# A 192-byte shift of the split weights in their ring slots, for the units whose weights are stationary

## The edit

The slots of `w_hi` and `w_lo` become 1088 elements long (4352 bytes) instead of 1024 (4096 bytes). In a column-form unit, the split weights start 48 elements (192 bytes) behind the slot's beginning; in a row-form unit, at its beginning. `w_raw` stays as it was. To make room in SBUF, `vec1`, `hn` and the arena shrink or move, some tiles of the arena are placed elsewhere, two small steps of GpSimd (the `c_bias` zeros and the load of `l_up`) come later, and the alignment asked for most large tensors is 256 bytes instead of 512.

```diff
+SHIFT = {'rows': 0, 'wide': 48, 'pair': 48, 'trio': 48, 'narrow': 48}
...
         w_raw = sb("w_raw", [P, RING, UNIT], align=ROW)
-        w_hi = sb("w_hi", [P, RING, UNIT], F32R, align=ROW)
-        w_lo = sb("w_lo", [P, RING, UNIT], F32R, align=ROW)
+        w_hi = sb("w_hi", [P, RING, UNIT + P // 2], F32R, align=ROW)
+        w_lo = sb("w_lo", [P, RING, UNIT + P // 2], F32R, align=ROW // 2)
...
-        h_hi = sb("h_hi", [P, KD, T], F32R, align=ROW)
-        h_lo = sb("h_lo", [P, KD, T], F32R, align=ROW)
+        h_hi = sb("h_hi", [P, KD, T], F32R, align=ROW // 2)
+        h_lo = sb("h_lo", [P, KD, T], F32R, align=ROW // 2)
...
-        vec1 = sb("vec1", [P, 80])
+        vec1 = sb("vec1", [P, 16])
...
-        hn = sb("hn", [P, 48])
...
-        ARENA = 83 * 256
+        ARENA = 163 * 128 + 16
...
+        def in_slot(w, n):
+            at = SHIFT[blocks[units[n][0]].kind]
+            return w[:, n % RING, at:at + unit_size(n)]
...
+            pool.wait_ge(sem("unit_used"), last_unit(phases["mem"][0] + 3) + 1)
             pool.memset(c_bias[:, :, :], 0.0).then_inc(sem("c_bias_ready"), 1)
...
-            pool.dma_start(l_up[0:16, :], dram["gla_w_up_2"].rearrange("l r n -> (l r) n")).then_inc(sem("up_landed"), 16)
...
             pool.wait_ge(sem("y_lo"), KB + 20)
+            pool.dma_start(l_up[0:16, :], dram["gla_w_up_2"].rearrange("l r n -> (l r) n")).then_inc(sem("up_landed"), 16)
...
-                act.activation(w_hi[:, slot, 0:size], w_raw[:, slot, 0:size], ACT.Copy).then_inc(sem("hi_done"), 1)
+                act.activation(in_slot(w_hi, n), w_raw[:, slot, 0:size], ACT.Copy).then_inc(sem("hi_done"), 1)
...
-                dve.tensor_tensor(w_lo[:, slot, 0:size], w_raw[:, slot, 0:size], w_hi[:, slot, 0:size].bitcast(F32), ALU.subtract)\
+                dve.tensor_tensor(in_slot(w_lo, n), w_raw[:, slot, 0:size], in_slot(w_hi, n).bitcast(F32), ALU.subtract)\
...
-                        wh, wl = (w[:, slot, j * 512:(j + 1) * 512] for w in (w_hi, w_lo))
+                        wh, wl = (in_slot(w, n)[:, j * 512:(j + 1) * 512] for w in (w_hi, w_lo))
...
-                        wh, wl = w_hi[:, slot, at:at + P], w_lo[:, slot, at:at + P]
+                        wh, wl = (in_slot(w, n)[:, at:at + P] for w in (w_hi, w_lo))
```

More of the change, by code:

```diff
@@ L209, in build @@
         small = sb("small", [P, 32])
-        hn = sb("hn", [P, 48])
         y_ctx = ExitStack()
-        y_hi = sb("y_hi", [P, KB, T], F32R, y_ctx, ROW)
-        y_lo = sb("y_lo", [P, KB, T], F32R, y_ctx, ROW)
-        ARENA = 83 * 256
+        y_hi = sb("y_hi", [P, KB, T], F32R, y_ctx, ROW // 2)
+        y_lo = sb("y_lo", [P, KB, T], F32R, y_ctx, ROW // 2)
+        ARENA = 163 * 128 + 16
         with ExitStack() as mem_ctx:
-            mem_lo = sb("mem_lo", [P, KD, T], F32R, mem_ctx, ROW)
-            mem_first = sb("mem_first", [P, KD // 2, T], F32R, mem_ctx, ROW)
-        arena = sb("arena", [P, ARENA], F32, y_ctx, ROW)
+            mem_lo = sb("mem_lo", [P, KD, T], F32R, mem_ctx, ROW // 2)
+            mem_first = sb("mem_first", [P, KD // 2, T], F32R, mem_ctx, ROW // 2)
+        arena = sb("arena", [P, ARENA], F32, y_ctx, ROW // 2)
         y_ctx.close()
-        f_hi = sb("f_hi", [P, KF, T], F32R, align=ROW)
-        f_lo = sb("f_lo", [P, KF, T], F32R, align=ROW)
+        f_hi = sb("f_hi", [P, KF, T], F32R, align=ROW // 2)
+        f_lo = sb("f_lo", [P, KF, T], F32R, align=ROW // 2)
         f_t = sb("f_t", [P, 2, UNIT])
@@ L260, in build @@
         cross = [ps[:, 2 * e:2 * e + 2, :].rearrange("p a b -> p (a b)") for e in range(2)]
-        rows1, rows2, m_work = area(16, P), area(16.5, P), area(82, P)
+        rows1, rows2, m_work = area(16, P), area(16.5, P), area(81, P)
         n_x, n_junk = [area(64, 2, 512), area(68, 2, 512)], area(72, 2, 512)
@@ L275, in build @@
         w2a2 = gain[:].rearrange("p (a b) -> p a b", a=2)
+        hn = gain[:, 0:48]
         r_z = [area(32, 2, T), area(34, 2, T)]
@@ L278, in build @@
         r_sg, r_kk, r_sq, r_rs = (area(38 + j, T) for j in range(4))
[L279 to L285, removed]
+        r_cs, r_cm0, r_e1, r_e2 = (area(42 + 1.015625 * j, NC, CHUNK + 1) for j in range(4))
+        r_k, r_r, r_v = area(46.0625, T), area(47.0625, T), area(48.0625, 2 * T)
+        r_ar, r_bt, r_kt, r_rk = area(50.0625, NQ, 2 * CHUNK), area(54.0625, 2 * T), area(56.0625, 2 * T), area(58.0625, 2 * T)
+        r_cm, r_x, r_xt, r_g = (area(60.0625 + 2 * j, NQ, CHUNK) for j in range(4))
+        r_akr, r_arb = area(68.0625, NQ, 2 * CHUNK), area(72.0625, NQ, CHUNK)
+        r_vt, r_btt, r_ktt = (area(74.0625 + 2 * j, NQ, CHUNK) for j in range(3))
+        r_s = area(80.0625, 2 * (NC - 1), CHUNK)
         r_w, r_u, r_sf = (v.rearrange("p (a b) -> p a b", b=CHUNK) for v in (r_bt, r_kt, r_rs))
@@ L304, in build @@
         cq_sq, c_sq = [area(0, UNIT), area(4, UNIT)], [area(48, UNIT), area(52, UNIT)]
-        c_bias = area(80, 2, T)
+        c_bias = area(16, 2, T)
         q_qk = area(0, 2 * 2 * UNIT)
@@ L310, in build @@
         l_q, l_k, l_z = area(24, 4, T), area(28, 4, T), area(72, KB, T)
-        l_down, l_up, l_v = area(80, T), area(81, 512), area(56, 2, BW)
+        l_down, l_up, l_v = area(80, T), area(18, 512), area(56, 2, BW)
         v_raw = [area(0, 3, T), area(3, 3, T)]
```

## The computation

```python
def hybrid_layer(x, mem, ...):
    proj = rms_norm(x, norm_g) @ w_in                  # 2048 -> 16512 columns
    ...                                                # three branches: ya, yb, yc
    mk, mv = jnp.split(rms_norm(mem, mem_norm_g) @ w_mem_kv, 2, axis=-1)
    ...
    merged = (jax.nn.sigmoid(ga) * (ya @ w_up_a)
              + jax.nn.sigmoid(gb) * (yb @ w_up_b)
              + jax.nn.sigmoid(gc) * (yc @ w_up_c))
    return x + merged @ w_o

def second_block(x, ...):
    proj = rms_norm_2(x, norm1_w[l]) @ w_in[l]
    ...                                                # three branches, gated: mixed
    x = x + mixed @ w_out[l]
    h2 = rms_norm_2(x, norm2_w[l])
    x = x + (jax.nn.silu(h2 @ w_ffn_gate[l]) * (h2 @ w_ffn_up[l])) @ w_ffn_down[l]
    return rms_norm_2(x, final_norm_w)
```

## Baseline

| | |
|---|---|
| time, median of 3 runs | 2939.3 us (2938.49 to 2941.96) |
| the profiled execution's own time | 2941.55 us |
| its span in the profile | 2939.8 us |
| TensorE matmul (PE) busy | 2904.4 us, 99% |
| VectorE (DVE) busy | 1607.9 us, 55% |
| ScalarE (ACT) busy | 1340.0 us, 46% |
| granted TensorE clock | 0.997 of full |
| DMA | 518.30 MB, mean 176 GB/s |
| chain that ended last | PE 98%, DVE 1%, ACT 1% |
| of it row form, L1609 to L1611 | 23%, 23%, 23% |
| of it column form, L1618 to L1620 | 7%, 7%, 7% |

### Profiler output for the unedited kernel

The page is one execution under the profiler, slowest core; times in us unless marked ns, Lnnn a source line. Parts: engine busy times, 40 slices in busy tenths (PEclk is TensorE's granted clock), DMA queues, the critical chain, the costliest instruction groups (busy, mean ns, idle before and its releaser), DMA issues.

```text
span 2939.8 us, 42673 instructions
## 1 busy us (share of the span) xinstructions
PE 2904.4 (99%) x18226; PEld 2512.5 (85%) x18226; DVE 1607.9 (55%) x1850; ACT 1340.0 (46%) x1527; POOL 71.8 (2%) x173
## 2 busy tenths in 40 slices
PE   7999999999999999999999999999999999999998
PEld 7979888888988888898998899888888888888886
DVE  5565655556656556554555466554654544544444
ACT  5452543544554454444445444444444444444443
POOL 5000000001000000000000000000000000000000
PEclk9999999999999999999999999999999999999999
DMA  6443444566665656656556655666656666666664
GB/s 209 123 139 114 133 128 117 165 194 184 223 194 186 187 157 193 194 152 191 166 159 189 190 153 163 201 184 203 199 181 193 188 191 187 191 190 204 194 193 150
DMA packets 356178, 518.30 MB, mean 176 GB/s; under 512 B 18288, under 2 KB 137220, under 8 KB 355220
## 3 DMA queue, kind: packets, MB, share of 16 engines
q1 hardware_dynamic: 355220, 512.37, 58.2%
q0 software_dynamic: 768, 3.20, 0.4%
HBM read 513.39 MB, written 2.11 MB: 175 GB/s over the span
## 4 chain that ended last, share of the span: by engine, by line
PE 98%; DVE 1%; ACT 1%; DMA 0%; issue 0%; SPq 0%; DVEq 0%; ACTq 0%
PE gp L1609 23%; PE gp L1610 23%; PE gp L1611 23%; PE gp L1618 7%; PE gp L1619 7%; PE gp L1620 7%; PE ps L1785 4%; PE ps L1667 1%; PE ps L1742 1%; PE ps L1773 1%; DMA gain<-in_norm_g 0%; PE ps L1763 0%; PE ps L1727 0%; PE ps L1995 0%; PE ps L1978 0%; PE ps L1986 0%
## 5 line engine op out<-in xcount | busy, mean ns | idle before, releaser
L1020 DVE TENSOR_TENSOR w_lo<-w_raw,w_hi 128x1024 fp32r<-128x1024 f32 (+2 forms) x976 | 1167.3, 1202 | 980.1 <-ACT w_hi L632 976.1
L632 ACT ACTIVATE w_hi<-w_raw 128x1024 fp32r<-128x1024 f32 (+2 forms) x976 | 1010.7, 1040 | 1129.0 <-PE gp L1611 888.1
L1609 PE MATMUL gp<-w_hi,h_hi 128*128 128x512 f32 x2112 | 832.8, 394 | 1.3 <-DVE w_lo L1020 1.3
L1611 PE MATMUL gp<-w_lo,h_hi 128*128 128x512 f32 x2112 | 822.6, 390 | 0.0
L1610 PE MATMUL gp<-w_hi,h_lo 128*128 128x512 f32 x2112 | 822.2, 389 | 0.0
L1618 PE MATMUL gp<-h_hi,w_hi 128*128 128x256 f32 x1696 | 495.8, 292 | 2.6 <-DVE h_lo L1085 2.6
L1619 PE MATMUL gp<-h_lo,w_hi 128*128 128x256 f32 x1696 | 481.5, 284 | 0.0
L1620 PE MATMUL gp<-h_hi,w_lo 128*128 128x256 f32 x1696 | 481.3, 284 | 0.0
L1609 PEld LDWEIGHTS gp<-w_hi,h_hi 128*128 128x128 f32 x2112 | 396.6, 188 | 83.6 <-DVE w_lo L1020 1.7
L1611 PEld LDWEIGHTS gp<-w_lo,h_hi 128*128 128x128 f32 x2112 | 396.4, 188 | 83.4
L1610 PEld LDWEIGHTS gp<-w_hi,h_lo 128*128 128x128 f32 x2112 | 396.7, 188 | 80.4 <-issue 0.5
(11 more groups left out here) (283 smaller groups left out, 1786.4 us busy)
## 6 DMA issues: line engine op xcount, KB each, us to landing
w_raw<-in_w_in SPq DMA_DIRECT2D x384, 512.0 KB, 3.9
w_raw<-in_w_ffn_gate SPq DMA_DIRECT2D x88, 512.0 KB, 4.4
w_raw<-in_w_ffn_up SPq DMA_DIRECT2D x88, 512.0 KB, 4.3
w_raw<-in_w_ffn_down SPq DMA_DIRECT2D x88, 512.0 KB, 4.1
w_raw<-in_w_in SPq DMA_DIRECT2D x136, 256.0 KB, 3.2
w_raw<-in_w_in SPq DMA_DIRECT2D x128, 192.0 KB, 3.1
w_raw<-in_w_mem_kv SPq DMA_DIRECT2D x32, 512.0 KB, 4.3
w_raw<-in_w_o SPq DMA_DIRECT2D x32, 512.0 KB, 4.3
```

The costliest lines, as they stand in the source:

```text
L632: act.activation(w_hi[:, slot, 0:size], w_raw[:, slot, 0:size], ACT.Copy).then_inc(sem("hi_done"), 1)
L1020: dve.tensor_tensor(w_lo[:, slot, 0:size], w_raw[:, slot, 0:size], w_hi[:, slot, 0:size].bitcast(F32), ALU.subtract)\
L1609: pe.matmul(o, xh, wh, start=(k == 0), stop=False)
L1611: ins = pe.matmul(o, xh, wl, start=False, stop=(k == last_k))
```

## On the chip

Run time stayed within half a per cent, down by 0.49%.

The changed kernel takes 2925.33 us (median of 6 runs, 2924.8 to 2927.27), against 2940.37 us of the kernel before on the same chip (6 runs, 2937.95 to 2941.96). The ratio is 0.9951, with a 95% interval of 0.9939 to 0.9963: by the ratio 14.4 us less, 10.9 to 17.9 us by the interval. (The two medians are 15.0 us apart.)

What follows compares the result with a forecast made beforehand. It took TensorE's matmul stream as the bound, so only the distance between matmul starts counts. The sum was 2939 less 31 us, about 6 ns per column matmul, giving 2908 us, with 2880 to 2945 us as the range.

Steps and rivals of the forecast that it cites:

- What bounds the kernel: Whole kernel: TensorE's matmul stream, 98% of the chain, bounds it, so only the distance between matmul starts can move the time.
- the 13 ns beyond the streaming: Both matmul forms: each matmul carries about 13 ns that isn't streaming; the shift can touch it only where weights are stationary.
- The size: Column-form matmuls, 5088 of them: up to 10 ns off each (51 us), half (26 us) or nothing; 31 us taken.
- about 6 ns per column matmul: Column-form matmuls, weights stationary: the gain taken for each, 31 us in all off 2939 us.
- a floor of about 3 ns: Attention matmul: eight passes at 216 ns each, two times 107 and only about 3 ns, so 13 ns isn't the engine's floor.
- the row form keeps its 227 ns: Row-form matmuls, weights moving: their distance between starts should stay at 227 ns.
- The way to slower: Slots 1 and 3: moving row-form weights pay 5 ns in half of 8928 matmuls, 22 us; slower by over 0.2%: 0.13.
- The small steps moved on GpSimd: GpSimd: the later steps stay ahead of their users by many units.
- the room that ScalarE, VectorE and the DMA have: ScalarE and VectorE, busy 46% and 55%, and the DMA: they have room for units 8% shorter.

## Review

### Why the prediction was right in the main on the mechanism and wrong in its size

**The main cause.** The change takes 14.4 us (10.9 to 17.9) off because it moves the stationary weights 192 bytes against the moving activations within 256 bytes. The mean distance between starts of column-form matmuls (128 columns of weights stationary, 256 columns of activations moving) falls from 119.84 to 117.13 ns, and 5088 of them make 13.8 us. With the shift alone set to 0 in the changed kernel, the time was 2939.55 us against 2939.77 us before, and the step 119.84 ns. That it is the difference of the two places was shown by moving the activations by the same 192 bytes: with the weights shifted by 192 bytes too the mean step was 119.8 ns again, and with the weights at 0 it was 116.2 ns.

**What bounds the kernel: right.** The prediction said that only the distance between starts of matmuls can move the time. In every timed run, that distance times the number of matmuls gives the measured difference to within 2 us.

**That the 13 ns beyond the streaming hang on how the two reads stand to each other: right in part.** The prediction took 107 of the 120 ns for the streaming of 256 columns (the row form's 227 ns for 512 columns less the column form's 120 ns), and put the other 13 ns down, if anything was to be won, to the places of the two reads. They do hang on it, in both forms: over eight places, 32 bytes apart, the mean column-form step went from 114.9 to 119.9 ns, and the row-form step (activations stationary, 512 columns of weights moving) from 227 to 234 ns. But only a piece of them could be had. The best of these means is 114.9 ns and no lasting column-form step was under 113 ns, which leaves 6 ns beyond the 107, and no place brought the row form under its 227 ns, so its 13 ns stayed.

**The size: the step that failed.** The prediction took "about 6 ns per column matmul", 31 us in all; it was 2.71 ns, 13.8 us. So the forecast of 2908 us was 17 us too low. The 6 ns were taken out of 10, from the 13 ns down to a floor of about 3 ns beyond the streaming, read from attention matmuls whose passes start 216 ns apart, and no row said how much of the 10 the shift would reach. That floor wasn't reached at any place, in either form. Why it doesn't carry over was not tested. It can't be the time between two starts alone: the row-form matmuls are 227 ns apart, more than the attention's, their loads begin 3.3 ns after the start of the matmul before, and they kept the 13 ns. What the runs show in place of one even gain is two paces, 113.3 ns and 117.8 ns. The stream with the weights 192 bytes on stayed in the slow one for 85% of the steps. Had all been at 113.3 ns, 6.5 ns x 5088 = 33 us would have gone, so the predicted 31 us would have needed the fast pace nearly throughout. With the column form's weights at 64 bytes instead of 192, 40% of the steps were in the fast pace, and the kernel took 2920.4 us. What puts the stream into one or the other stays open. In the trace of the changed kernel every stretch of steps without a pause or another matmul between them keeps one pace, the longest for 670 steps. With 64 bytes, some stretches begin with one to four slow steps and then turn fast.

The Trainium skill, in "TensorE: Matmul & The Clock Gate", under "Step-by-step: what each phase is for", says of the two read ports of TensorE that "Loading the next tile's weights doesn't steal SBUF read bandwidth from the running matmul." Here the measurement differs: with the same loads and the same matmuls, the difference of the two addresses alone moved the column-form step between 115 and 120 ns and the row-form step between 227 and 234 ns. So the pace depends on where the two operands stand to each other, and the measurement decides; whether it is the reads themselves that meet, no run shows.

**That the row form keeps its 227 ns: right.** It went from 226.94 to 226.99 ns.

**The way to slower: its premise was wrong.** It feared that slots which begin on an odd multiple of 256 bytes would slow the moving weights. In a kernel that changed the shift every four units, in both forms, a shift of 256 bytes gave the row form 227.3 ns and one of 0 gave 227.1 ns, so nothing showed there. A shift that isn't a multiple of 256 bytes does cost the row form, 2 to 7 ns, but the change leaves the row form alone. With the row form shifted by 192 bytes as well, the kernel took 2983.6 us, 43.5 us more than before.

**The small steps moved on GpSimd, and the room that ScalarE, VectorE and the DMA have: right.** With the shift taken back and all of these left in, the time was that of the kernel before (ratio 0.9999, 0.999 to 1.0009).

### What to carry to other kernels

Where a stream of matmuls is the bound and each has its own weight load, compare the distance between starts with the time the columns take, and try where the stationary and the moving operand begin relative to each other, in 32-byte or 64-byte steps within 256 bytes. One kernel that changes the offset every few units gives the whole curve from a single trace, here to within 2 ns in the column form; each form of matmul has its own best place, and here the best place of one (difference 0) was among the worst of the other. When such a gain is sized, don't take the floor from another kind of matmul, as here from attention matmuls in float32 of 216 ns each, for a stream in fp32r: try it on the stream in question, and look at the spread of its steps and not only at their mean.

### What the runs showed of the hardware that was not expected

- The step of a matmul with its own load depends on the difference of the two begin addresses (weights less activations) modulo 256 bytes, tried in steps of 32 bytes: with the activations moving, 256 columns take from 114.9 ns (64 bytes) to 119.9 ns (160 bytes), and with the weights moving, 512 columns take from 227.1 ns (0 bytes) to 234.2 ns (160 bytes). The two forms don't have the same best place.
- At one and the same difference of 192 bytes a stream of 256-column matmuls runs at 113.3 ns or at 117.8 ns per step. It keeps its pace until a pause or another matmul; 15% of the steps were at the fast pace in the change, and 40% with 64 bytes. The pace goes with the place in the program: the same four stretches of 88 steps in the convolution were fast with 192 bytes, with 64 bytes, and with both forms shifted by 192.
- The weight load of the column form is recorded with 192 or 193 ns at a difference of 0 and 188 ns at 192 bytes. In the row form it has 188 ns at either, although its matmul step changes by 6.5 ns: there the loss is not in the length of the load's record.
- Shifting one of three loads brought two thirds of the gain, spread over all three steps (118.8, 118.3 and 116.5 ns against 120).
